# Making layer 1's filters during layer 0's attention, and running two norms token tile by token tile

## The edit

The filters of layer 1 are made in layer 0. The network's products (hid0, hid1) and the eight tap products stand between the latent products and the heads; the sines' arguments, the window products and the adding of absolute values go to GpSimd. The sum over the taps is one pair of products (norm_f) where it was eight. The eight spectra (filtF) stand between and behind the heads' attention; VectorE copies each one out unscaled and a DMA stores it to device memory. In layer 1 one DMA brings them back, and the result of the inverse transform is multiplied by the reciprocal of the sum, in place of the spectra. The norms norm0b and norm1 go token tile by token tile: the first tile's sum, squares, scaling and transposes are put ahead of the end of the products that the second needs. The row of mod1a goes ahead of the coef stage, and its job and the first wq job move forward in the stream of weights. The core of the diff:

```diff
--- before
+++ after
...
-JOB_COUNTS = [[("mod0", 4), ("in", 5), ("small", 1), ("mod0a", 1), ("mod0b", 3), ("mod0c", 2), ("mod0d", 2), ("mod1b", 3), ("out", 2),
-               ("mod1a", 1), ("keys", 1), ("wq", 4), ("mod1c", 4), ("uv", UVJOBS)],
+JOB_COUNTS = [[("mod0", 4), ("in", 5), ("small", 1), ("mod0a", 1), ("mod0b", 3), ("mod0c", 2), ("mod0d", 2), ("mod1b", 3), ("mod1a", 1),
+               ("out", 2), ("wq0", 1), ("keys", 1), ("wq", 3), ("mod1c", 4), ("uv", UVJOBS)],
...
-          ("qkvT", 3, 1), ("up", 10, 1), ("mod0b", 6, 1), ("mod0c", (0, 1, 8, 9), 1),
-          ("headT", 16, 1), ("score0", (0, 1), MLA_HEADS // 2), ("score1", (5, 6), MLA_HEADS // 2),
+          ("hid0", (6,), 1), ("qkvT", 3, 1), ("up", 10, 1), ("hid1", (7,), 1), ("mod0b", 6, 1), ("mod0c", (0, 1, 8, 9), 1),
+          ("filt", (6, 7, 14, 15, 22, 23, 30, 31), 1), ("headT", 16, 1), ("norm_f", (7,), 1), ("filtF", (7, 15, 23, 31, 39, 47, 55, 63), 1),
...
+        filt = [[area(24320, D), gate_bc[:].rearrange("p k t -> p (k t)")], [area(25344, D), shared[:, 1024:2048]]]
+        hid = area(21056, 2, T)
+        htmp = area(21568, 2, T)
+        fbias = area(22592, 2)
+        asum = area(26368, D)
+        absf = [area(22080, 512), area(21568, 512)]
+        fdft = area(8256, 2048)
+        staged = [shared[:, 2560:3072], area(26892, 512)]
+        rsum = area(21056, 512)
+        rnorm = area(12288, 512)
+        kept = nc.dram_tensor("kept", (P, 4 * D), F32).ap()
+        kept_norm = nc.dram_tensor("kept_norm", (P, 512), F32).ap()
...
+            def sine_argument(n):
+
+                pool.wait_ge(s("net_in"), n + 1)
+                a, k_ = htmp[0:64, 0, :], htmp[0:64, 1, :]
+                part = hid[0:64, n, :]
+                magic, two_pi = 12582912.0, 2 * np.pi
+                c1 = float(np.float32(6.28125))
+                c2 = float(np.float32(round((two_pi - c1) * 2 ** 20) / 2 ** 20))
+                c3 = float(np.float32(two_pi - c1 - c2))
+                net(G.tensor_scalar(k_, a, float(1 / two_pi), magic, ALU.mult, ALU.add))
+                net(G.tensor_scalar(k_, k_, -magic, None, ALU.add))
+                for c in (c1, c2, c3):
+                    net(G.tensor_scalar(part, k_, c, None, ALU.mult))
+                    net(G.tensor_tensor(a, a, part, ALU.subtract))
+                tell(pool, G.tensor_scalar(a, a, 3.1415925, -3.1415925, ALU.min, ALU.max), "sin_in", n + 1)
...
+            def add_sizes(n):
+
+                c = slice(512 * (n % 2), 512 * (n % 2) + 512)
+                pool.wait_ge(s("sizes"), n + 1)
+                if n >= 2:
+                    net(G.tensor_tensor(asum[:, c], asum[:, c], absf[n % 2], ALU.add))
+                    tell(pool, G.memset(fbias[:, 0:1], 0.0), "sizes_added", n + 1)
+                else:
+                    tell(pool, G.tensor_copy(asum[:, c], absf[n % 2]), "sizes_added", n + 1)
+            for n in range(8):
+                t, part = n // 4, n % 4
+                c = slice(512 * (part % 2), 512 * (part % 2) + 512)
+                piece = filt[t][part // 2][:, c]
+                pool.wait_ge(s("filt_out"), n + 1)
+                ins = G.tensor_tensor(piece, piece, window[:, t, c], ALU.mult)
+                if t == 0 and part >= 2:
+                    net(ins)
+                    ins = G.memset(piece[0:1, :], 0.0)
+                ins.then_inc(s("windowed"), 1)
+                if n > 1:
+                    add_sizes(n - 2)
+            bank_full(pool, "headT", 15)
+            pool.dma_start(fdft, io["dft"]).then_inc(s("fdft_in"), 16)
+            for n in (6, 7):
+                add_sizes(n)
+            pool.wait_ge(s("norm_kept"), 1)
+            pool.dma_start(kept_norm, rsum).then_inc(s("norm_stored"), 16)
+            for n in range(8):
+                pool.wait_ge(s("staged"), n + 1)
+                f, h = n % 4, n // 4
+                pool.dma_start(kept[:, D * f + 512 * h:D * f + 512 * h + 512], staged[n % 2]).then_inc(
+                    s("kept%d" % (n % 2)), 16)
...
             pool.wait_ge(s("x_new"), 2)
-            pool.dma_start(filter_w, io["filter"]).then_inc(s("filter_in"), 16)
-            pool.dma_start(window, io["window"]).then_inc(s("filter_in"), 16)
+            pool.wait_ge(s("norm_stored"), 16)
+            pool.dma_start(rnorm, kept_norm).then_inc(s("norm_in"), 16)
             for n in range(16):
                 weight_lo("in", 1, "in1", n)
+            bank_full(pool, "in1", ig(15))
+            for n in range(2):
+                pool.wait_ge(s("kept%d" % n), 64)
+            pool.dma_start(area(8192, 4 * D), kept).then_inc(s("spectra_in"), 16)
 
...
+            def norm_transposes(stage, tiles=range(TILES), back=False):
...
             def out_product():
-                for j in range(2):
-                    job = JOB[("out", 0)] + j
-                    landed(pe, job)
-                    w = slot(job).rearrange("p (k n) -> p k n", k=KD)
-                    for t in range(TILES):
-                        token_product("out0", TILES * j + t, w, 512, t, back=j == 1 and t == 0)
+                for t in range(TILES):
+                    for j in range(2):
+                        job = JOB[("out", 0)] + j
+                        if t == 0:
+                            landed(pe, job)
+                        w = slot(job).rearrange("p (k n) -> p k n", k=KD)
+                        token_product("out0", TILES * t + j, w, 512, t, back=t == 1 and j == 1)
+                        if t == 1 and j == 0:
+                            norm_transposes("norm0b", [0])
 
...
+            pe.wait_ge(s("hid_ready"), 1)
+            b = bank_free(pe, "hid1", 7)
+            full(mm(b[0:64, 0:T], w2, hid[0:64, 0, :], start=True, stop=True), 7)
+
+            def filter_taps(first, last):
+
+                for n in range(first, last):
+                    t, part = n // 4, n % 4
+                    g = GROUPS["filt"][n]
+                    b = bank_free(pe, "filt", g)
+                    full(mm(b, hid[0:64, 1, t * P:(t + 1) * P], filter_w[:, 512 * part:512 * part + 512],
+                            start=True, stop=True), g)
+            adaln_row("mod0b", 0)
+            adaln_row("mod0b", 1)
+            adaln_columns("mod0b", 0)
+            pe.wait_ge(s("filter_in"), 16)
+            pe.wait_ge(s("hid_ready"), 2)
+            filter_taps(0, 2)
+            adaln_row("mod0b", 2)
+            adaln_columns("mod0b", 1)
+            filter_taps(2, 4)
+            adaln_columns("mod0b", 2)
+            adaln_row("mod0c", 0)
+            filter_taps(4, 6)
+            adaln_row("mod0c", 1)
+            adaln_columns("mod0c", 0)
+            filter_taps(6, 8)
+            adaln_columns("mod0c", 1)
...
+            def filter_spectrum(n):
+
+                f, h = n % 4, n // 4
+                g = GROUPS["filtF"][n]
+                if n == 0:
+                    pe.wait_ge(s("fdft_in"), 16)
+                b = bank_free(pe, "filtF", g)
+                for m, (mat, part) in enumerate(((Fz, 0), (Fb, 1))):
+                    for t in range(TILES):
+                        ins = mm(b, mat[:, t, f * P:(f + 1) * P], filt[t][part][:, 512 * h:512 * h + 512],
+                                 start=m == 0 and t == 0, stop=m == 1 and t == 1)
+                full(ins, g)
             scores(0)
             scores(1)
+            pe.wait_ge(s("sizes_added"), 8)
+            b = bank_free(pe, "norm_f", 7)
+            for h in range(2):
+                ins = mm(b[HALF[h], :], ones[:, 0:LANE], asum[:, 512 * h:512 * h + 512], start=True, stop=True)
+            full(ins, 7)
             for h in range(MLA_HEADS):
                 pe.wait_ge(s("probs"), h + 1)
                 for t in range(TILES):
@@ -817,6 +943,7 @@
                     full(ins, 2 + t)
                 if h + 2 < MLA_HEADS:
                     scores(h + 2)
+                filter_spectrum(h)
...
+            filter_spectrum(4)
             pe.wait_ge(s("kk_squares"), 1)
             for m in range(PAIRS):
                 b = bank_free(pe, "knorm", m)
                 full(mm(b[:, 0:T], headones[:], ksum[:, m, :], start=True, stop=True), m)
+            for n in range(5, 8):
+                filter_spectrum(n)
...
+            norm_transposes("norm1", [0])
             for n in range(2):
                 adaln_row("mod1e", n)
-            norm_transposes("norm1")
-            for n in range(2):
-                adaln_columns("mod1e", n)
+            norm_transposes("norm1", [1], back=True)
             pe.wait_ge(s("x_parts"), TILES * SPLIT["norm1"] + TILES)
-            w3, zpos = filter_w[0:64, 0:2048], filter_w[0:33, 2048:2304]
-            w1, w2 = filter_w[0:33, 2304:2368], filter_w[0:64, 2368:2432]
-
-            def filter_sums(h):
-
-                pe.wait_ge(s("abs_ready"), 4 * h + 4)
-                b = bank_free(pe, "norm_f", 4 + h)
-                for m in range(4):
-                    ins = mm(b, ones[:], absf[:, m, :], start=m == 0, stop=m == 3)
```

(167 more changed lines are left out.)

212 lines of the change are left out of this document (96 added, 116 removed), and 2 rows, old and new, of the table STAGES.

## What the kernel has to compute

```python
def hyena_filters(L, w1, b1, w2, b2, w3, freq):
    ...
    hid = jnp.sin(fr * (zpos @ w1.astype(f32) + b1.astype(f32)))
    hid = jnp.sin(fr * (hid @ w2.astype(f32) + b2.astype(f32)))
    filt = hid @ w3.astype(f32)
    ...
    h_f = filt[:, :D_MODEL] * window
    h_b = filt[:, D_MODEL:] * window
    circ = jnp.concatenate([h_f, jnp.zeros((1, D_MODEL), f32), h_b[:0:-1]], axis=0)
    return circ / jnp.sum(jnp.abs(circ), axis=0, keepdims=True)

def hyena_mixer(h, p):
    ...
    zin = (x1 * v).astype(jnp.float32)
    filt_f = jnp.fft.rfft(hyena_filters(L, f_w1, f_b1, f_w2, f_b2, f_w3, f_freq), axis=0)
    conv = jnp.fft.irfft(jnp.fft.rfft(zin, n=2 * L, axis=1) * filt_f, n=2 * L, axis=1)[:, :L]
    y = conv + zin * bias.astype(jnp.float32)
    return (x0 * y.astype(h.dtype)) @ w_out

def rmsnorm(x, g):
    xf = x.astype(jnp.float32)
    y = xf * lax.rsqrt(jnp.mean(xf * xf, axis=-1, keepdims=True) + EPS)
    return (y * g.astype(jnp.float32)).astype(x.dtype)
```

## The kernel as it stood

| what | value |
|---|---|
| time, median of 3 runs | 1723.41 us (1721.18 to 1831.92) |
| profiled execution, its own time | 1740.33 us |
| its span, slowest core (core 4) | 1738.5 us |
| spans of the 8 cores | 1708.6 to 1738.5 us |
| mean granted TensorE clock, by core | 0.896 to 0.911 |
| busy PE, DVE, ACT, POOL | 1470.9, 972.9, 364.4, 410.1 us |
| granted clock 120 to 150, 150 to 180, 180 to 210, 210 to 250 us | 0.70, 0.57, 0.56, 0.73 |
| DMA share of the same four stretches | 0.80, 0.58, 0.00, 0.08 |
| granted clock 1350 to 1400, 1400 to 1440, 1440 to 1480 us | 0.99, 0.89, 1.00 |
| DMA share of the same three | 0.34, 0.37, 0.10 |

### Profiler output for the unedited kernel

One profiled execution on the slowest core, in us unless ns is written; L12 is line 12 of the kernel. 1 busy time (PEld: TensorE's weight loads), 2 busy tenths in 40 slices (PEclk: granted clock), 3 DMA queues, 4 the chain that ended last, 5 costly groups with the idle time before them and its releaser, 6 DMA issues. The chain is left out here.

```text
span 1738.5 us, 31520 instructions; the slowest of 8 cores (1708.6 to 1738.5 us)
## 1 busy us (share of the span) xinstructions
PE 1470.9 (85%) x13057; PEld 1193.4 (69%) x13057; DVE 972.9 (56%) x2475; ACT 364.4 (21%) x978; POOL 410.1 (24%) x374
## 2 busy tenths in 40 slices
PE   4887968987797899998999999998997989656564
PEld 2853447887395899998999999998895844221111
DVE  0846265456359766665666665665744954153343
ACT  2522262222253221110111111110005420210000
POOL 0610001222170201222222222222203500026553
PEclk8885577999998899998999999999997989867878
DMA  9657035000336657998999999998874330549995
GB/s 285 219 193 245 1 103 190 4 4 15 121 146 206 221 198 276 314 331 282 317 328 331 330 329 326 320 332 297 310 248 191 119 147 20 228 145 324 326 337 203
DMA packets 59007, 385.11 MB, mean 222 GB/s; under 512 B 8349, under 2 KB 9246, under 8 KB 43890
## 3 DMA queue, kind: packets, MB, share of 16 engines
q1 hardware_dynamic: 20018, 241.02, 39.3%
q0 software_dynamic: 38848, 142.09, 25.7%
HBM read 382.51 MB, written 0.57 MB: 220 GB/s over the span
## 5 line engine op out<-in xcount | busy, mean ns | idle before, releaser
L1034 PE MATMUL psum<-hT,ring 128*128 128x176 f32 x2048 | 360.1, 323 | 2.4 <-DMA ring<-in_stream 1.6
L1047 PE MATMUL psum<-shared,ring 128*128 128x176 f32 x2048 | 338.3, 317 | 3.5 <-DVE shared L1881 3.5
L1034 PEld LDWEIGHTS psum<-hT,ring 128*128 128x128 f32 x2048 | 320.0, 195 | 3.3 <-issue 2.3
L1047 PEld LDWEIGHTS psum<-shared,ring 128*128 128x128 f32 x2048 | 314.4, 192 | 4.3 <-issue 2.5
L1845 DVE TENSOR_REDUCE arena<-psum 128x128 f32<-128x384 f32 x154 | 85.8, 557 | 191.7 <-PE psum L1003 191.1
L585 POOL DMA_INDIRECT arena<-in_u_rows,shared x80 | 76.5, 957 | 311.3 <-DVE arena L1853 310.3
L585 POOL DMA_INDIRECT arena<-in_v_rows,shared x80 | 76.2, 953 | 204.8 <-DVE shared L1861 164.9
L863 PE MATMUL psum<-arena 64*64 64x64 f32 x3200 | 114.7, 224 | 9.5 <-issue 8.4
L2049 DVE SCALAR_TENSOR_TENSOR arena<-ring,psum 128x1024 f32<-128x1024 f32 x52 | 63.5, 1222 | 103.2 <-DMA ring<-in_u_rows,shared 103.2
L863 PEld LDWEIGHTS psum<-arena 64*64 64x64 f32 x3200 | 109.0, 139 | 13.2 <-issue 11.0
L638 PE MATMUL psum<-ring,condB 128*32 128x512 f32 x384 | 65.6, 825 | 56.1 <-DMA ring<-in_stream 55.8
(11 more groups left out here) (415 smaller groups left out, 2049.9 us busy)
## 6 DMA issues: line engine op xcount, KB each, us to landing
ring<-in_stream SPq DMA_DIRECT2D x111, 2048.0 KB, 12.0
ring<-in_stream SPq DMA_DIRECT2D x2, 1024.0 KB, 5.8
arena<-in_stream SPq DMA_DIRECT2D x1, 2048.0 KB, 11.6
arena<-in_u_rows,shared POOLq DMA_INDIRECT x80, 15.7
arena<-in_v_rows,shared POOLq DMA_INDIRECT x80, 15.9
arena<-in_filter POOLq DMA_DIRECT2D x1, 1216.0 KB, 6.1
x<-in_x SPq DMA_DIRECT2D x1, 1024.0 KB, 20.6
arena<-in_window POOLq DMA_DIRECT2D x1, 1024.0 KB, 12.9
```

The lines of the kernel that those rows point to most:

```text
L1034: ins = mm(psum[:, HBANK[n % 2], 0:DENSE], u[:, k * P:(k + 1) * P], hT[:, k, 0:DENSE], start=k == 0, stop=k == KD - 1)
L1047: ins = mm(psum[:, c // 2, DENSE * (c % 2):DENSE * (c % 2 + 1)], v[:, c * P:(c + 1) * P], gw[:, n % 2, :], start=n == 0 and c % 2 == 0, st ...
```

## On the chip

Faster: a run takes 1.2% less time than it did.

The changed kernel took 1703.85 us (median of 4 runs, 1697.61 to 1744.87) beside 1723.61 us before: a ratio of 0.9878, with a 95% interval of 0.9842 to 0.9914. Timed again later, it took 1719.73 us beside 1741.18 us, 0.9851 (0.9814 to 0.9888). The medians hold all runs, the ratios leave out those in which the cores of a die ran at a lower clock, so the gain is told by the ratios: 21 us and 26 us, under 2%.

What follows compares the result with a forecast made beforehand. The prediction took TensorE's order of work to set the end where the change acts. It summed 61 us from layer 1 plus 11 from the norms minus 38 in layer 0: 34 us less, 1690 us, range 1668 to 1713.

Steps and rivals of the forecast that it cites:

- Removing the filters' products and waits from layer 1 gives 61 us: Layer 1: filter sums, taps, network products and 27.7 us of spectra leave TensorE's order, together about 61 us, all on the path.
- VectorE should keep pace with 3 us per input product: Layer 1's input products: VectorE, losing sine arguments and eight window products, keeps up with 3 us per product.
- reloading the spectra should be hidden: Layer 1: reloading the spectra stands behind x0's products and the transposes, so it should be hidden.
- The same products cost 38 us in layer 0: Layer 0: taps 3, spectra 27, norm product 3, network 1, ScalarE held by absolute values 4; about 38 us.
- The taps and the network: Layer 0: taps fall into weight waits, about 3 us of 9 remaining; the network adds 1 us.
- the eight spectra, taken at 27 us: Layer 0: spectra, 3.5 us each at full clock, about 6.9 at half, taken as 33 us less about 6 in waits.
- the 0.56 of the kernel before: Part of layer 0's attention: granted clock 0.56, taken as the half clock at which a spectrum costs about 6.9 us.
- The norms by tiles save 6 and 5 us: Norms tile by tile: about 6 us saved ahead of wk0, about 5 at norm1, where column products move into input products.

## Looking back

### Why the prediction was right in direction and too large in size

The forecast was 1690 us, 34 us less, in a range of 1668 to 1713 us; the kernel took 1703.85 us, 19.8 us less, and 26 us less when both kernels were timed again. **The main cause of the outcome is the filters' work leaving layer 1's path: from the join of the experts to the transposes of zT it takes 95 us in place of 149 (94 to 98 on the sixteen cores of two executions, 148 to 150 before), and about 19 us of that are paid in layer 0 before the scan.** With the filters alone moved and the norms left as they were, the kernel was 1.5% faster (ratio 0.9849, 0.9761 to 0.9936), so they carry the gain. Below, "the two executions" are the two that were profiled of each kernel.

- *Removing the filters' products and waits from layer 1 gives 61 us.* The mechanism was right and the term was over-sized. With the filters alone moved, the first input product to zT takes 70.2 us in place of 123.5: 53 us. Two steps failed. The first is "VectorE should keep pace with 3 us per input product". VectorE's convolution steps, 0.41 to 0.49 us alone, take up to 2.7 us while GpSimd subtracts for the next weights; ScalarE, in order, waits for VectorE before it makes the next weights' high part, and in the end TensorE waits for GpSimd: 6.2 us in that kernel, 4.0 us in the whole change, where it waited on nobody's weights before. VectorE's steps were stretched in the kernel before too; there a tap product of 1.1 us stood behind each of eight input products, and TensorE did not wait. With three quarters of GpSimd's subtraction left out for 12 of the 16 products, these waits were gone and 4.7 us came back. The Trainium skill, page "SBUF — State Buffer", section "Who interferes with whom", says that VectorE and GpSimd share a pair of SBUF ports, which is an exclusive lock, and that a VectorE instruction with two inputs in SBUF contends with a GpSimd instruction that reads SBUF; the trace agrees, with VectorE's 2.66 us beside GpSimd's 2.40 us, started together. The second step is that reloading the spectra should be hidden. Nothing waits for the reload itself, but the 512 KB of the DFT table are loaded beside its 2 MB and take 8.7 to 11.0 us to land, where 1 MB took 4.7 to 6.0 before, and zT waits 1.4 to 4.1 us for them. No run left the reload out.
- *The sum has no term behind zT.* It was put at nothing without a reason, and it cost 5 us: zT to the gathered experts takes 104.7 us in place of 99.8. TensorE's idle time there is the same, 30 us and 31 us before (medians); its products take longer, 75 us busy in place of 69, and the clock shows why. In the 38 us behind the first transpose of zT the granted clock was 1.00 on fourteen of sixteen cores before and 0.96 on two; after the change it was 0.79 to 0.96. In the changed kernel the three cores with 0.96 took 99.0 to 101.3 us, like the kernel before, and the four with 0.79 to 0.82 took 104.2 to 107.8. Before, 28 us of unbroken spectra ran right ahead of zT; now TensorE waits for the DFT table and on short steps there. That the 5 us go with the lower clock is shown by these cores; that the missing spectra are what lowered it, no run isolated.
- *The same products cost 38 us in layer 0.* Measured by the start of the scan: 12 us in the first pair of executions and 26 us in the second, 19 on average. The taps and the network cost 6 us ahead of the heads, where 4 were forecast. The over-sized term is the eight spectra, taken at 27 us: 33, between their 28 at the full clock and 55 at the lower one, less 6 us of waits. The three behind the head norms cost what their products take, 10.8 us. The five ahead of them are 17 us more of products at the full clock, and yet the heads' loop is 36.7 us long in place of 35.1 and 33.3. The waits that they fill account for about 6 us; the rest is the clock, for which the forecast went by the 0.56 of the kernel before: TensorE's busy time in the loop rose only from 28.8 to 36.0 us on core 4, as the granted clock was 0.98 in place of 0.65. Over all cores it was 0.59 to 0.83 before (two executions) and 0.73 to 0.99 with the spectra in the loop (five). The loop is still not the same on every core: with most of its spectra left out it took 28 us on some cores and 36 us on others of the same run, and with whole ones 36 to 48 us over five executions.
- *The norms by tiles save 6 and 5 us.* norm0b, ahead of the products wk0 of layer 0: 6 us, as forecast (45.9 to 40.0 us from the output product to wk0). norm1: 0.8 us. It brings the first input product 5.8 us forward, but mod1e's columns, moved behind it, cost about 5 us there (75.2 us from the first input product to zT, 70.2 with the columns in front). VectorE's scaling of the two tiles took 0.75 and 4.06 us, the second beside 4.69 us of GpSimd's work on the weights; before, the two took 3.70 us together.
- *The sum has no term for moving mod1a's row and its job.* Put at nothing, it costs 4.9 us behind the scan (20.8 us, not 15.9), nearly what norm0b gains. The earlier row hands its slot back earlier, and the 2 MB load that follows runs together with the four loads of 64 KB for which VectorE waits. With the slot handed back at the output product the stretch took 16.4 us on every core.

The terms that were measured add up to 54 + 6 - 19 - 5 - 5 = 31 us less on a median core. That this is near the forecast's 34 is luck: the gains were put about 12 us too high, the cost 19 us too high, and 10 us of losses were not in the sum. The times moved by less, 21 us at first and 26 us when both kernels were timed again. The gap does not come from the time being the slowest core's: where both kernels were timed side by side, the median core fell by 26 us (1721.7 to 1695.7) as the slowest did. It comes from adding two unlike pairs of executions. By the second pair alone the terms give 25 us, close to the 26 of the times. By the first pair they give 38, close to the 39 by which the median cores of these two executions differ; there the execution of the kernel before that was profiled was 17 us over its timed median. What makes the start of the scan differ by 8 us between two executions of one kernel, and the dense experts by 20 us between cores of one execution, no run here separates.

### What to carry to other kernels

Work that depends on no input is worth moving out of a stage where TensorE has it on the path alone; count what it costs elsewhere by the waits that are there and by the granted clock that the stage has with the work in it (here 0.98 in place of 0.65), and look for what the emptied stage meets next (here VectorE against GpSimd, then a table's load beside a larger one, then a lower clock). A weight slot that is handed back earlier starts a large load earlier: look what small loads are under way at that moment, and who waits for them. Compare stretches on all cores, and profile the kernel before twice, before any sum of stretches is held against the time.

### What the runs showed of the hardware that was not expected

- In one execution of one program, the same loop had mean granted clocks of 0.70 and 0.97 on two cores, and a pair of 384-column products took 1.64 us on one and 0.91 us on the other. The loop took 36 and 28 us.
- The last of four loads of 64 KB took 7.2 to 8.8 us to land when a 2 MB load was issued 0.2 us before it, 2.4 to 3.2 us without. A load of 512 KB took 8.7 to 11.0 us, issued 0.8 us behind one of 2 MB; one of 1 MB, without, 4.7 to 6.0.
- With 17 us of products (at the full clock) put into a loop of 35.1 us in which TensorE was idle for 6.3 us, the loop took 36.5 us: the granted clock was 0.98, and 0.65 before.
- The same products behind zT took TensorE 69 us at one granted clock and 75 us at a lower one, with equal idle time.
- A VectorE step of 0.49 us became 2.66 us beside a GpSimd subtraction of 2.40 us.
